# The last attention unit of a layer with a third score bank, another order of its filler work, and RMS squares on ScalarE

### What is the reference?

```python
# layer 0
s = einsum('bqhd,bkhd->bhqk', q, k) * scale + c[:, :, q, None] - c[:, :, None, k]   # c: cumulated log forget gates
o = einsum('bhqk,bkhd->bqhd', softmax(where(mask, s, -inf)), v)
# layer 1
s = einsum('bqhmd,bkhmd->bhmqk', q, k) * scale + bias[None, :, None]                # T5 bias by distance
p = softmax(where(mask, s, -inf))
a = p[:, :, 0] - lam * p[:, :, 1]
o = einsum('bhqk,bkhe->bqhe', a, v)
o = o * rsqrt(mean(o * o, axis=-1) + RMS_EPS) * subln_g * (1.0 - lambda_init)
# both
y = (o * silu(z)) @ w_out
x = layer_norm(ALPHA * x + y, ln_g, ln_b)
```

### What does the change do?

In the last unit of each layer scores rotate through banks 0, 1 and 2, the product with V runs three steps behind, and the fillers use bank 3 alone; in the other units banks and lag are as before. The 20 z quanta are due by step 36 (before: step 84), the 16 output-projection quanta from step 64 to step 140 (before: 86 to 142). In all units of layer 1 the squares of the head outputs, with their row sums, go from VectorE to ScalarE; they are emitted two steps behind the finalize (before: one), and the normalisation six steps behind (before: four).

```diff
+                qbanks, lag = ((0, 1, 2), 3) if u == 7 else ((0, 1), 2)
...
-                    return I, m, j, t % NPT, i0, 2 * I + 2 - i0, t % 2
+                    return I, m, j, t % NPT, i0, 2 * I + 2 - i0, qbanks[t % len(qbanks)]
...
                     def squares():
-                        P.op("dve", lambda e: e.scalar_tensor_tensor(out=sqj[:, :], in0=ov[:, k, :], scalar=1.0, in1=ov[:, k, :],
-                                                                     op0=ALU.mult, op1=ALU.mult, accum_out=c(3)),
+                        P.op("act", lambda e: e.activation(out=sqj[:, :], in_=ov[:, k, :], func=AF.Square, accum_out=c(3)),
                              reads=r_ov(k, k + 1), writes=rL(6432, 6944) + rc(3))
...
-                    defer(1, squares)
+                    defer(2, squares)
                     if k == 1:
                         for f in applies:
-                            defer(4, f)
+                            defer(6, f)
 
-                for t in range(T + 2):
+                for t in range(T + lag):
                     if t < T:
                         qk(t)
                         ex(t)
                     yield
-                    if t - 2 >= 0:
-                        pv(t - 2)
+                    if t - lag >= 0:
+                        pv(t - lag)
                     tick()
...
-                merge(attn_unit(7), 146, rest(), lambda i: min(20, i * 20 // 84) + max(0, min(16, (i - 86) * 16 // 56)), events)
+                pbank["of"] = (3,)
+                merge(attn_unit(7), 147, rest(), lambda i: min(20, i * 20 // 36) + max(0, min(16, (i - 64) * 16 // 76)), events)
                 pbank["of"] = (0, 1, 2, 3)
```

### What does the profiler show before the change?

How to read it: one execution, slowest core, us unless ns; L and a number is a source line. 1 busy time by engine, 2 the same in 40 slices (tenths; PEclk the granted TensorE clock), 3 DMA queues, 4 the chain that set the end, 5 groups by cost and what they waited for, 6 DMA issues and landing times.

```text
span 3070.5 us, 62479 instructions; the slowest of 8 cores (3037.9 to 3070.5 us)
## 1 busy us (share of the span) xinstructions
PE 2926.9 (95%) x21268; PEld 1970.5 (64%) x21268; DVE 1179.1 (38%) x3200; ACT 1190.4 (39%) x2912; POOL 156.3 (5%) x313
## 2 busy tenths in 40 slices
PE   6999999999999997899999999999999999978998
PEld 2667685858676776434475858686767677665443
DVE  0122222232323233346414454444444444444555
ACT  0035454545444555533303333333333333335222
POOL 1000000000000000000000000000000000010000
PEclk8889999999999999999999999999999999989999
DMA  9212121221212128589721111112011111137565
GB/s 154 42 33 36 37 34 37 34 50 37 37 36 37 36 63 112 112 213 232 186 42 35 34 37 34 35 21 50 20 38 33 36 36 34 24 82 114 148 194 168
DMA packets 177907, 212.83 MB, mean 69 GB/s; under 512 B 105376, under 2 KB 158400, under 8 KB 160448
## 3 DMA queue, kind: packets, MB, share of 16 engines
q0 software_dynamic: 37952, 162.64, 24.6%
q1 hardware_dynamic: 139648, 46.21, 7.7%
HBM read 224.13 MB, written 51.90 MB: 90 GB/s over the span
## 4 chain that ended last, share of the span: by engine, by line
PE 88%; DMA 3%; issue 3%; DVE 3%; ACT 2%; POOL 1%; SPq 0%; DVEq 0%; ACTq 0%; POOLq 0%
PE pb L472 29%; PE pb L450 27%; PE pb L790 13%; PE pb L648 10%; PE pb L613 8%; DMA W<-w_in 1%; ACT M L635 1%; DVE pb L627 1%; ACT M L639 0%; DMA E<-x 0%; POOL rin L699 0%; DVE M L686 0%; DVE L L691 0%; DMA escr<-M 0%; DMA E<-x1d 0%
## 5 line engine op out<-in xcount | busy, mean ns | idle before, releaser
L472 PE MATMUL pb<-W,H 128*128 128x256 bf16 x8192 | 1061.2, 276 | 7.6 <-DMA W<-w_in 7.6
L450 PE MATMUL pb<-H,W 128*128 128x512 bf16 x4096 | 1019.2, 384 | 22.2 <-DMA H<-x_t 22.2
L472 PEld LDWEIGHTS pb<-W,H 128*128 128x128 bf16 x8192 | 806.9, 99 | 106.5 <-issue 9.7
L648 PE MATMUL pb<-H,M 128*128 128x129 bf16 (+1 forms) x4352 | 706.3, 248 | 2.3 <-ACT M L635 1.3
L635 ACT ACTIVATE M<-pb,L 128x256 bf16<-128x256 f32 (+1 forms) x1152 | 505.0, 460 | 480.6 <-PE pb L613 301.3
L639 ACT ACTIVATE M<-pb 128x256 bf16<-128x256 f32 (+1 forms) x1152 | 408.9, 371 | 725.0 <-PE pb L613 351.5
L613 PE MATMUL pb<-H 128*128 128x256 bf16 (+1 forms) x2304 | 603.8, 268 | 87.7 <-ACT M L639 39.3
L450 PEld LDWEIGHTS pb<-H,W 128*128 128x128 bf16 x4096 | 398.1, 99 | 360.0 <-issue 67.5
L648 PEld LDWEIGHTS pb<-H,M 128*128 128x128 bf16 x4352 | 423.2, 98 | 190.8 <-issue 3.9
L790 PE MATMUL pb<-H,W 128*128 128x512 bf16 x2048 | 456.4, 383 | 6.6 <-DVE E L797 6.0
L790 PEld LDWEIGHTS pb<-H,W 128*128 128x128 bf16 x2048 | 200.3, 99 | 250.7 <-issue 22.2
(11 more groups left out here) (77 smaller groups left out, 925.6 us busy)
## 6 DMA issues: line engine op xcount, KB each, us to landing
W<-w_in POOLq DMA_DIRECT2D x61, 1024.0 KB, 8.1
gd<-M SPq DMA_DIRECT2D x128, 128.0 KB, 2.3
E<-x POOLq DMA_DIRECT2D x16, 1024.0 KB, 7.6
H<-w_out POOLq DMA_DIRECT2D x16, 1024.0 KB, 33.5
x1d<-E POOLq DMA_DIRECT2D x16, 1024.0 KB, 6.0
E<-x1d POOLq DMA_DIRECT2D x16, 1024.0 KB, 5.5
y<-E POOLq DMA_DIRECT2D x15, 1024.0 KB, 4.6
H<-x_t POOLq DMA_DIRECT2D x6, 1024.0 KB, 50.3
```

What stands on the lines that cost most here:

```text
L450: ins = e.matmul(pb[bk][:, :], lhsT=W[slot][:, kc, m * 128:(m + 1) * 128], rhs=half_slice(Xn, kc, tc * 512, (tc + 1) * 512), start=(kc == ...
L472: ins = e.matmul(pb[bk][:, bb * 256:(bb + 1) * 256], lhsT=half_slice(Xn, kc, b * 128, (b + 1) * 128), rhs=W[slot][:, kc, :], start=(kc == ...
L648: P.op("pe", lambda e, k=k, out=out, rhs=rhs, i=i: e.matmul(out, lhsT=Pt[s][:, k * 128:(k + 1) * 128], rhs=rhs, start=(j == 0), stop=(j == ...
```

### What were the times without the change?

| | us |
|---|---|
| time, median of 3 runs | 3062.59 (3048.41 to 3063.57) |
| profiled execution, its own time | 3072.32 |
| its span (slowest core; the cores: 3037.9 to 3070.5) | 3070.5 |
| TensorE busy | 2926.9 (95%) |
| VectorE busy | 1179.1 (38%) |
| ScalarE busy | 1190.4 (39%) |
| GpSimd busy | 156.3 (5%) |

### What did the forecast say?

TensorE was taken to set the time almost everywhere, except in each layer's last attention unit, where score matmuls wait for exponentials. 22 + 3.5 - 6.5 = 19 us less gave 3044 us, range 3024 to 3063.

### Faster or slower?

Change in run time: -1.2%.

The changed kernel takes 3026.82 us (median; 3021.96 to 3030.67), the kernel before 3063.08 us in the same comparison. The ratio is 0.9881, 95% interval 0.9837 to 0.9924: about 36 us less (23 to 50). Medians of runs over 8 cores contain some executions in which one die runs slower; the ratios here leave those out.

A forecast was written before the change was run, and what follows sets the result against it.

The forecast's parts named there:

- the exponentials then set the pace in the steps without a filler: Last attention units, steps 36 to 64: no filler at all, exponentials set the pace, three banks should keep them running.
- two thirds of 34 us back (22 us): Last attention unit of each layer: of 34 us of score matmuls waiting for exponentials, 22 us were expected back.
- The rows with the 18.0 and 16.1 us: Profile rows of score matmuls waiting for the exponential in the last units: 18.0 us first layer, 16.1 us second.
- The early z pieces: Last units: z projection pieces fill the first 36 steps, part of the change expected to bring 22 us back.
- charged 6.5 us: Last units: four waits of 1.28 us in each for the one projection bank, 10 us, of which 6 or 7 charged.
- the evacuation (0.60 and 0.69 us): Last units: tanh (0.60 us) and multiply (0.69 us) must empty the projection bank before the next z piece begins.
- Half of 6.9 us: Start of the second layer's last unit: lower granted clock costs about 6.9 us, of which 3.5 us should come back.
- save next to nothing: Middle units of the second layer: TensorE busy 157.1 of 160 us, so squares taken off VectorE save next to nothing.
- The feared loss: All eight units: squares in ScalarE's queue might delay exponentials, 0.2 us each, 26 us lost; chance of slower 0.07.

### Why was the prediction right in direction and low in size?

The forecast was 19 us less, 3044 us; measured were 3026.8 us, about 36 us less (23 to 50). "Last unit" is the last attention unit of a layer, timed from its first to its last exponential, as the median of the 8 cores.

**The main cause is the third score bank.** With it alone (and the lag of three steps and the single filler bank that came with it) the last units fell from 99.7 to 92.5 us in layer 0 and from 118.6 to 105.7 us in layer 1, and the kernel to 0.9939 of its time. With a fifth buffer for the stores of the head outputs added, layer 0's unit fell to 82.4 us. The forecast had this mechanism: score matmuls wait for the exponential that frees their bank. The timeline of layer 0 shows why a bank removes the wait. With two banks ScalarE's pattern is two exponentials in 0.84 us, then 0.20 us of waiting for the scores: 1.04 us for two. With three banks eight follow each other in 3.08 us: 0.77 us for two. As the forecast had it, the exponentials then set the pace in the steps without a filler: ScalarE was busy 10.1 of 11.0 us. The Trainium skill says in "ScalarE: Activation LUTs" (What ACT_TABLE_LOAD costs) that activations that follow each other directly overlap by about 93 ns. The trace agrees: 2 x 0.47 - 0.84 is 0.10 us.

**The lag is not the cause.** With three banks and the product with V two steps behind, the units took 86.8 and 106.4 us (90.5 and 105.6 with three steps; the 3.7 us in layer 0 are a late store, told below).

**The waits were summed too low: 46.8 us and not 34.** The forecast wanted two thirds of 34 us back (22 us). The rows with the 18.0 and 16.1 us begin about 10 us after the units do (on that core the units run from 1176.4 to 1276.0 and from 2726.9 to 2846.6 us); over the whole units TensorE waits 24.2 and 22.6 us for the exponential. The bank alone gave 17.3 us in layer 0 (five store buffers) and 12.9 us in layer 1, 30 us, with its single filler bank and the change of the clock already in it. Of the 30 us, 18 us are waits for the exponential that went (24.0 to 10.7 and 23.1 to 18.5 us, means of the cores). TensorE's busy time in the two units fell as well, from 74.4 to 69.9 and from 91.8 to 86.4 us, for the same matmuls; no run shows why.

**The early z pieces were credited with a part of the gain and give almost none.** These are the fillers from the z projection, due by step 36 instead of 84; the forecast let them fill the first 36 steps as part of getting the 22 us back. With the new order of all fillers alone, on two banks, the units took 99.5 and 115.7 us, 0.2 and 2.9 us less than before. On top of three banks the order costs: 82.4 against 85.8 us in layer 0 (five store buffers in both), 105.7 against 107.9 us in layer 1 (four buffers, squares on VectorE in both). The forecast had charged 6.5 us for projections that wait until tanh and multiply have emptied their one bank. On the slowest core of the changed kernel these waits are 5.9 us in layer 0 and 10.8 us in layer 1, 16.7 us. Most of that is traded against other waits: in the two pairs above the projections' waits rise by 5.6 and 6.8 us and the waits for the exponential fall by 5.5 and 5.3 us (means of the cores). So the net price of the order, 3.4 + 2.2 = 5.6 us, lies near the charge, but not by the forecast's working, and where the rest of it comes from is not shown. The forecast also let the evacuation (0.60 and 0.69 us) start at once; in the longest wait, 4.5 us in layer 1, the tanh began 3.9 us after the piece had ended, because in ScalarE's queue it stood behind exponentials that waited for VectorE and behind a square.

**That 22.2 us for the two last units came out near the forecast's 19 us is partly luck.** The bank gave more than was forecast, and the order of the fillers and a late store took part of it back.

**The clock.** Half of 6.9 us was to come back. In layer 1's last unit the granted clock of steps 0 to 36 (0.65, 0.79 and 0.86 in three stretches of 12) rose to 0.79, 0.87 and 0.90, but those steps now hold more fillers and took 44.3 us instead of 42.1. With the bank alone, and as few fillers as before, they took 33.7 us at 0.87, 0.83 and 0.91: 8.4 of the 12.9 us that the bank gave in layer 1. Over the whole unit the clock went from 0.91 to 0.93 in layer 1, and in layer 0 from 0.98 to 0.96. No run separated the clock's share.

**The squares.** The forecast said that in the middle units of layer 1, where TensorE is busy 157.1 of 160 us, they save next to nothing. They saved 3.8 us over seven units, half of it (1.9 us) in unit 6, which has fewer fillers; and 2.3 us in the last unit. With the squares alone back on VectorE, the kernel took 0.9924 instead of 0.9881 of the time before; the intervals overlap. The feared loss, 26 us from squares that hold up the exponentials in ScalarE's queue, did not come: none of the seven middle units became longer, though a square costs 0.42 us and its read-out 0.19 us on ScalarE.

**What the forecast did not see** is that the lag of three puts a store behind two long loads. The last unit of layer 0 issues two transposed loads at step 14, and they held the issuing queue for 26.4 us. With the product two steps behind, as in the kernel before, the store of the second block of queries is issued just ahead of them; with three steps it came just behind them, VectorE waited 7.4 us for its buffer, and the mask additions for the next scores stood behind that in VectorE's queue. Two changes undo it: with two steps the unit took 86.8 us and with five store buffers 85.8 us instead of 90.5, both without the wait, though the whole kernel showed no further gain (0.9892 and 0.9881, against 0.9881).

**What is left.** The medians of the two last units and the squares explain 26 us, their means over the cores 28.5 us. Of the remaining 9 to 10 us no run ties a part to the change. In the profiled executions about 5 us of the difference of the means come from two cores of the kernel before that began their attention 20 us late. The rest, the last stage above all, is inside the interval of the ratio and not explained.

### What carries over to other kernels?

Where matmul and activation take turns on two PSUM banks, look at the activation engine's timeline: a pattern of two instructions and a gap, with the matmul as releaser, is a reason to try a third bank; here the gaps of 0.20 us went. Sum such waits over the whole stage: windows that began 10 us late showed 34 of 46.8 us. Bring fillers forward only if their own bank is emptied between them; concentrated on a single bank they trade one wait for another. And when a step is delayed, look at what it issues: here one step more of lag put a store behind two long loads on the same queue.

### What was not expected of the hardware?

- Exponentials of 128x256 that are recorded with 0.47 us each run at 0.385 us each in a row of eight (3.08 us). The third bank gave 30 us in the two last units, while the recorded waits for the exponential fell by 18 us.
- In layer 0, with the new order of the fillers and two banks, the granted clock fell from 1.00 to 0.79 in steps 36 to 50 and to 0.50, the 1.2 GHz level, in steps 50 to 64 (medians of the cores), after TensorE had been busy 5.2 of 8.4 us. Those steps took 8.4 us like the 14 steps before them; ScalarE was busy 5.7 us in the first 14 and 6.2 us in the second. With three banks TensorE was busy 4.4 of 5.8 us in steps 36 to 50 and kept 1.00.
- Two transposed loads of one 128-row block each took the issuing queue 11.2 and 15.2 us, and a store issued behind them needed 15.6 us, while the DMA engines were loaded by weight loads (window share 1.1 to 1.24); the median store of the whole kernel lands in 2.1 us.
